# Hybrid DeltaNet, band attention and PEER layer: the triangular inverse grows by four per step, and attention scores of neighbouring key tiles come from one product

## The chip, the cores and the metric

The kernel runs on one core of one Trainium2 chip. The metric is the device time of one launch in microseconds (us), taken as the median of several runs. The engines are TensorE (PE), VectorE (DVE), ScalarE (ACT), GpSimd (POOL) and SyncE (SP). Each works through its own list of instructions strictly in order. They wait for each other through semaphores.

## What is computed

One layer over 1024 prompt frames and 64 sample frames of width 1024: norm, one input projection, two mixers side by side (gated DeltaNet with 4 heads of 128, and softmax attention with 8 heads of 64 over a band of chunks), an output projection, and then a PEER expert mixer. The change touches the two mixers. Of the DeltaNet, this matters:

```python
A = jnp.where(strict, beta[..., :, None] * kk * decay, 0.0)
T = lax.linalg.triangular_solve(eye + A, eye, left_side=True, lower=True, unit_diagonal=True)
u = T @ (v * beta[..., None])
w = T @ (k * (beta * jnp.exp(gc))[..., None])
# then, chunk after chunk:
v_new = u_i - w_i @ S
o = (q_i * jnp.exp(gc_i)[..., None]) @ S + qk_i @ v_new
S = S * jnp.exp(g_last)[..., None, None] + jnp.einsum('bhcd,bhce->bhde', k_dec, v_new)
```

The kernel works in tiles of 128 frames in place of chunks of 64, so for every tile and head it needs the inverse of a unit triangular 128x128 matrix. Of the attention, this matters:

```python
s = jnp.einsum('bnqhd,bnkhd->bhnqk', q, kb) * (D ** -0.5) + rel_bias
p = softmax(s, axis=-1)
out = jnp.einsum('bhnqk,bnkhd->bnqhd', p, vb)
```

## The kernel before

The layer runs as stages one after another: norm and projection (to 438 us of the trace), the mixer (`mix_tiles`, 439 to 1175 us), the second norm and routing (to about 1700 us), and the experts (to the end). All data is fp32.

`mix_tiles` goes through nine token tiles, eight of the prompt (0 to 7) and one of the sample (8). For each tile there are four programs: `front` (convolution, norms, decays, the matrix AT), `core` (the inverse, then the DeltaNet recurrence), `attend` (eight heads of attention) and `finish` (output projection). `run_tiles` interleaves `core(t)`, `attend(t)`, `finish(t - 1)` and `front(t + 1)`. Every engine's list is laid out by hand: a step says `yield <tick>`, and the steps of the four programs are merged by tick, 0 to about 37 per tile. The tick fixes the place in the list and nothing else, and at run time every instruction waits for its semaphores in that order.

The names: X, Y and Z are one PSUM bank each, seen as `X3`, `Y3`, `Z3` with four heads. `T` and `Z` in SBUF hold the growing inverse and its transpose for four heads, `W` a masked product. `heads(out, lhs, rhs)` issues one product for each of the four heads, called a product set here. The inverse starts with 2x2 blocks and doubles the block six times (`lv`, levels 1 to 6). One level is a set `w` (AT with T, into X), a mask on DVE (`W`, out of X), a set `t` (into Y), a set `z` (into X), and two subtractions on DVE (`T`, `Z`). Level 6 has no `t`. `core_tick` puts a level on every fourth tick, the first two earlier. The updated `Z` at the end of a level is needed by the next level's set `w`.

In `attend`, head h has scores `sc` (one product for each key tile in the band, up to five, into `SC`), bias and maximum on DVE (`sm`, `nt`), the exponential on ACT (`exp`), transposes of the probabilities (`pt`), their copy to `probT` (`ptc`, on ACT, but for head 3 on DVE) and the product with the values (`pv`). Keys lie in `kT` in a ring of `KV_RING` = 6 slots.

On ACT, `front` also has two table loads, with the two SiLU steps between them, at tick 15.9, and the steps `sqln`, `rsq` and `csq` at 18.5 to 19.2. They wait for the last group of taps of the convolution on DVE (`tap23`, tick 15.7).

## Time and profile before

| what | value |
|---|---|
| median of 3 runs | 3903.18 us (3896.68 to 3913.41) |
| the profiled execution | 3904.89 us, of which the span of instructions is 3903.1 us |
| mixer, from its first step to its last addition | 439 to 1175 us, 736 us |
| PE busy in the whole span | 84%, DVE 65%, POOL 43%, ACT 28% |
| mean granted PE clock | 0.916 of full speed |
| experts, from about 1700 us | some 2200 us |

The page's own chain of waits covers only the end of the experts, so the mixer is read from other views: the busy times cut at the starts of the nine tiles (the first four transposes of each `core`), and the instructions of each engine in order of time. An engine's idle time says what it waited for. A PE block's own duration overlaps the next block, so its cost is read as the distance from its start to the start of the next one.

### The profile page before, as it was taken

Reading aid. Unit: us, or ns where it says so; the run is one execution under the profiler, and the core shown is the slowest. Engines: PE = TensorE matmul, PEld = TensorE weight load, DVE = VectorE, ACT = ScalarE, POOL = GpSimd, SP = SyncE. Lnnn points to the kernel's source line nnn. Section 1 sums busy time; section 2 is a strip of 40 time slices with the busy share of each in tenths; the row PEclk is TensorE's granted clock in tenths of the full one; section 3 lists DMA queues with packets and bytes.
Section 4 is the critical chain, followed back from the end, with each engine's and each line's share of the span. In section 5 each row is a group of like instructions: output and inputs, shape, how many; then the busy total and the mean of one; then the engine's idle time right before and its main releaser. Section 6 shows DMA issues by size and latency. Waiting matters only on the chain. (4 is left out here: it accounts for less than half of the span.)

```text
span 3903.1 us, 46559 instructions
## 1 busy us (share of the span) xinstructions
PE 3270.4 (84%) x16942; PEld 2491.2 (64%) x16942; DVE 2519.8 (65%) x5627; ACT 1089.3 (28%) x2099; POOL 1697.8 (43%) x1334
## 2 busy tenths in 40 slices
PE   5999688999985877295777998899998999998887
PEld 4888567787764766294555666666666666665554
DVE  3000277767633999895998777777777777776333
ACT  3111234334413111293112222222222222222221
POOL 1000000000000333395677777777777777676553
PEclk7999799999987888597888999999999999999999
DMA  5222301111013000088999999999999999999887
GB/s 144 83 85 83 128 33 52 39 47 58 19 33 120 27 22 11 24 251 282 344 343 366 411 394 390 385 404 392 389 392 396 405 385 397 380 394 353 335 327 251
DMA packets 301089, 914.66 MB, mean 234 GB/s; under 512 B 27846, under 2 KB 111982, under 8 KB 283228
## 3 DMA queue, kind: packets, MB, share of 16 engines
q0 software_dynamic: 167520, 610.29, 40.3%
q1 hardware_dynamic: 133372, 301.79, 22.0%
q8 instruction: 117, 1.92, 0.2%
q14 instruction: 80, 0.66, 0.0%
HBM read 848.84 MB, written 64.32 MB: 234 GB/s over the span
## 5 line engine op out<-in xcount | busy, mean ns | idle before, releaser
L1041 POOL DMA_INDIRECT ex_row_u<-in_u_rows,eid_u x570 | 718.9, 1261 | 353.6 <-DVE ex_dots L1116 234.1
L1047 POOL DMA_INDIRECT ex_row_v<-in_v_rows,eid_v x576 | 711.4, 1235 | 304.4 <-issue 156.2
L1116 DVE CUSTOM_DVE_ANT_0 ex_row_u<-ex_row_u,ex_h2n 128x1024 f32<-128x1024 f32 x576 | 702.1, 1226 | 25.2 <-DMA ex_row_u<-in_u_rows,eid_u 25.0
L1227 PE MATMUL ex_psum_v<-ex_a_hi,ex_v_hi 128*128 128x512 f32 x1024 | 429.6, 420 | 158.8 <-DVE ex_y L1169 141.9
L669 POOL TENSOR_TENSOR rt_w_lo<-rt_w_raw,rt_w_hi 128x1024 fp32r<-128x1024 f32 x16 | 37.6, 2363 | 1198.3 <-ACT rt_w_hi L435 1198.3
L1169 DVE TENSOR_TENSOR ex_y<-ex_y,ex_psum_v 128x512 f32<-128x512 f32 x504 | 340.1, 684 | 218.1 <-PE ex_psum_v L1227 217.8
L1211 PE MATMUL ex_psum_u<-h2d_hi,ex_u_hi 128*128 128x512 f32 x1024 | 411.9, 402 | 29.6 <-PEq L732 23.4
L1227 PE MATMUL ex_psum_v<-ex_a_lo,ex_v_hi 128*128 128x512 f32 x1024 | 417.2, 407 | 0.0
L1195 PE MATMUL ex_psum_g<-ex_row_v,ex_mask 128*32 128x512 f32 x2304 | 326.6, 691 | 108.0 <-ACT ex_mask L1080 92.5
L1227 PE MATMUL ex_psum_v<-ex_a_hi,ex_v_lo 128*128 128x512 f32 x1024 | 415.2, 405 | 0.0
L1211 PE MATMUL ex_psum_u<-h2d_lo,ex_u_hi 128*128 128x512 f32 x1024 | 403.8, 394 | 0.0
L1211 PE MATMUL ex_psum_u<-h2d_hi,ex_u_lo 128*128 128x512 f32 x1024 | 401.1, 392 | 0.0
L1227 PEld LDWEIGHTS ex_psum_v<-ex_a_hi,ex_v_hi 128*128 128x128 f32 x1024 | 202.0, 197 | 288.7 <-DVE ex_y L1169 158.0
L1090 ACT ACTIVATE ex_v_hi<-ex_v_raw 128x2048 fp32r<-128x2048 f32 x64 | 122.7, 1917 | 817.3 <-PE ex_psum_v L1227 817.3
L1148 DVE TENSOR_TENSOR ex_act_f<-ex_act_f,ex_gate 128x512 f32<-128x512 f32 x128 | 88.5, 692 | 354.8 <-ACT ex_act_f L1098 354.8
L1211 PEld LDWEIGHTS ex_psum_u<-h2d_hi,ex_u_hi 128*128 128x128 f32 x1024 | 194.0, 189 | 133.5 <-issue 86.8
L1195 PEld LDWEIGHTS ex_psum_g<-ex_row_v,ex_mask 128*32 128x32 f32 x2304 | 66.1, 119 | 276.7 <-issue 170.2
L1098 ACT ACTIVATE ex_act_f<-ex_psum_u 128x512 f32<-128x512 f32 x128 | 76.5, 598 | 558.7 <-PE ex_psum_u L1211 558.7
L1227 PEld LDWEIGHTS ex_psum_v<-ex_a_hi,ex_v_lo 128*128 128x128 f32 x1024 | 203.0, 198 | 45.5
L1227 PEld LDWEIGHTS ex_psum_v<-ex_a_lo,ex_v_hi 128*128 128x128 f32 x1024 | 202.9, 198 | 39.4
L1211 PEld LDWEIGHTS ex_psum_u<-h2d_hi,ex_u_lo 128*128 128x128 f32 x1024 | 194.2, 190 | 42.7
L1211 PEld LDWEIGHTS ex_psum_u<-h2d_lo,ex_u_hi 128*128 128x128 f32 x1024 | 194.3, 190 | 38.1
(306 smaller groups left out, 5680.2 us busy)
## 6 DMA issues: line engine op xcount, KB each, us to landing
ex_u_raw<-in_u SPq DMA_DIRECT2D x64, 1024.0 KB, 8.0
ex_v_raw<-in_v SPq DMA_DIRECT2D x64, 1024.0 KB, 7.9
gates<-gt_out SPq DMA_DIRECT2D x8, 4096.0 KB, 15.9
ex_gate<-gates SPq DMA_DIRECT2D x64, 512.0 KB, 6.8
mx_pj<-proj SPq DMA_DIRECT2D x9, 1796.0 KB, 7.3
...
```

What stands on the lines that cost most here:

```text
L669: nc.gpsimd.tensor_tensor(w_lo[:, p, :, :], w_raw[:, p, :, :], w_hi[:, p, :, :].bitcast(F32), ALU.subtract).then_inc(w_low, 1)
L1041: nc.gpsimd.indirect_dma_start(row_u[:, r % UR, :], None, u_rows, bass.IndirectOffsetOnAxis(eid_u[:, r:r + 1], 0)).then_inc(u_row[r % UR], 16)
L1047: nc.gpsimd.indirect_dma_start(row_v[:, r % VR, :], None, v_rows, bass.IndirectOffsetOnAxis(eid_v[:, V_TOK[r]:V_TOK[r] + 1], 0)).then_inc( ...
L1090: nc.scalar.activation(v_hi[:, :, :], v_raw[:, :, :], ACT.Copy).then_inc(v_high, 1)
L1098: nc.scalar.activation(act_f[:, i % 2, :], psum_u[:, i % 2, :], ACT.Gelu).then_inc(active, 1)
L1116: nc.vector.tensor_tensor_reduce(row_u[:, r % UR, :], row_u[:, r % UR, :], h2n[:, n % 2, :], 1.0, 0.0, ALU.mult, ALU.add, dots[:, n % 2, r ...
L1148: nc.vector.tensor_tensor(by_block, by_block, gate[:, :, j, :], ALU.mult).then_inc(gated, 1)
L1169: ins = nc.vector.tensor_tensor(y[:, d, :], y[:, d, :], psum_v[:, i % VB, :], ALU.add)
L1195: last = nc.tensor.matmul(psum_g[VQ * q:VQ * (q + 1), half, :], mask[:, k % MR, q, :], row_v[:, (4 * k + q) % VR, half * 512:(half + 1) * ...
L1211: last = nc.tensor.matmul(psum_u[:, i % 2, :], a[:, j, k, :], b[:, k, :], start=(m == 0), stop=(m == 3 * KD - 1))
L1227: last = nc.tensor.matmul(psum_v[:, i % VB, :], a[:, j, d * P:(d + 1) * P], b[:, (s - 1) % 2, j, :], start=(m == 0), stop=(m == 3 * JG - 1))
```

## The change

The inverse now grows by four per step, in three steps (`GROW` = 2, 8, 32: block sizes 2 to 8, 8 to 32, 32 to 128). A step has five sets: `r` (AT with T, into X), masked by DVE to `W`; `v` (W with Z, into Y), copied by ACT to a new tile `V`; `vv` (W with V, into X), added by DVE to `Z` (`U`); `u` (W with the updated Z, into Y), subtracted by DVE (`Z`); and `t`, four transposes of Z into X, copied by ACT to `T`. The last step has no `t`. The steps lie 9.4 ticks apart, with 0.94 ticks from one part to the next. Scores of key tiles that lie in neighbouring ring slots are computed by one product of up to 512 columns. Three of the constant masks are left out of the constants.

```diff
-LEVELS = 7
+GROW = (2, 8, 32)
...
+        def key_runs(slots):
+            runs = []
+            for n, s in enumerate(slots):
+                if runs and runs[-1][1] + runs[-1][2] == s and n != 512 // P:
+                    runs[-1][2] += 1
+                else:
+                    runs.append([n, s, 1])
+            return runs
...
-            early = {1: (1.7, 2.0, 4.2, 4.35), 2: (7.2, 8.4, 10, 11)}
-            return early[s][part] if s in early else 4 * s + part
+            return 1.7 + 0.94 * (10 * s + part)
...
+                for s in range(len(GROW)):
+                    yield core_tick(s, 3)
+                    on(act, cp, t, f"v{s}")
+                    step(ca, f"V{s}", V[:, :, :], Y3, ACT.Copy)
+                    if s < last_grow:
+                        yield core_tick(s, 9)
+                        on(act, cp, t, f"t{s}")
+                        step(ca, f"T{s}", T[:, :, :], X3, ACT.Copy)
...
-                for s in lv:
+                for s in range(len(GROW)):
                     yield core_tick(s, 1)
-                    on(dve, cp, t, f"w{s}")
-                    step(cd, f"W{s}", tt_(W[:, :, :], X3, level(s), ALU.mult))
-                    yield core_tick(s, 3)
-                    if s < lv[-1]:
-                        on(dve, cp, t, f"t{s}")
-                        step(cd, f"T{s}", tt_(T[:, :, :], T[:, :, :], Y3, ALU.subtract))
-                    on(dve, cp, t, f"z{s}")
-                    step(cd, f"Z{s}", tt_(Z[:, :, :], Z[:, :, :], X3, ALU.subtract))
+                    on(dve, cp, t, f"r{s}")
+                    step(cd, f"R{s}", tt_(W[:, :, :], X3, within(2 + s), ALU.mult))
+                    yield core_tick(s, 5)
+                    on(dve, cp, t, f"vv{s}")
+                    step(cd, f"U{s}", tt_(Z[:, :, :], Z[:, :, :], X3, ALU.add))
+                    yield core_tick(s, 7)
+                    on(dve, cp, t, f"u{s}")
+                    step(cd, f"Z{s}", tt_(Z[:, :, :], Z[:, :, :], Y3, ALU.subtract))
...
-                    done(cp, f"w{s}", heads(X3, AT[:, par, :, :], T))
+                        on(pe, ca, t, f"T{s - 1}")
+                    done(cp, f"r{s}", heads(X3, AT[:, par, :, :], T))
                     yield core_tick(s, 2)
-                    on(pe, cd, t, f"W{s}")
-                    if s < lv[-1]:
-                        done(cp, f"t{s}", heads(Y3, Z, W))
-                    done(cp, f"z{s}", heads(X3, W, Z))
+                    on(pe, cd, t, f"R{s}")
+                    done(cp, f"v{s}", heads(Y3, W, Z))
+                    yield core_tick(s, 4)
+                    on(pe, ca, t, f"V{s}")
+                    done(cp, f"vv{s}", heads(X3, W, V))
+                    yield core_tick(s, 6)
+                    on(pe, cd, t, f"U{s}")
+                    done(cp, f"u{s}", heads(Y3, W, Z))
+                    if s < last_grow:
+                        yield core_tick(s, 8)
+                        on(pe, cd, t, f"Z{s}")
+                        for h in range(H_DN):
+                            last = tr(X3[:, h, :], Z[:, h, :], ident)
+                        done(cp, f"t{s}", last)
...
-                        for n, s in enumerate(slots):
-                            last = mm(SC[:, n * P:(n + 1) * P], qT[r, t % 2, h // 2, :], kT[r, h // 2, s, :],
-                                      start=True, stop=True)
+                        for n, s, m in key_runs(slots):
+                            last = mm(SC[:, n * P:(n + m) * P], qT[r, t % 2, h // 2, :],
+                                      kT[r, h // 2, s:s + m, :].rearrange("p s n -> p (s n)"), start=True, stop=True)
```

The change moves instructions at two places that matter below. Both are shown for token tile 6. A PE row names the moving operand and then the one held in the array: `mx_AT` stands for the sets `w` and `r`, `mx_kT,mx_qT` for scores, `mx_prob` for `pt`, `mx_probT` for `pv`, and `mx_wide` for the transposes `qT` and `kT` of `front`.

The first place is the middle of the chain, ticks 12 to 15. PE before (the sets `t` and `z` of level 3):

```order
L2077 MATMUL mx_bank<-mx_kT,mx_qT 128x128 x5
L2088 MATMUL mx_bank<-mx_consts,mx_prob 128x128 x5
L1939 MATMUL mx_bank<-mx_W,mx_Z 128x128 x4
L1939 MATMUL mx_bank<-mx_Z,mx_W 128x128 x4
L2069 MATMUL mx_bank<-mx_vh,mx_probT 128x64 x5
```

PE now (`v`, then scores, `pt`, and `vv` of step 1 somewhat later):

```order
L2111 MATMUL mx_bank<-mx_kT,mx_qT 128x512
L2111 MATMUL mx_bank<-mx_kT,mx_qT 128x128
L2122 MATMUL mx_bank<-mx_consts,mx_prob 128x128 x5
L1960 MATMUL mx_bank<-mx_V,mx_W 128x128 x4
L2103 MATMUL mx_bank<-mx_vh,mx_probT 128x64 x5
```

Behind `pt` of head 2 there now stands the set that reads `mx_V`; before, it was two sets that read `mx_W`, which DVE had written.

ACT at the same place, before:

```order
L1609 ACTIVATE mx_brow<-mx_bank 128x512 [waits mx_front_pe]
L1609 ACTIVATE mx_qg<-mx_grow 128x512 [waits mx_core_dve,mx_core_pe,mx_front_act]
L1609 ACTIVATE mx_probT<-mx_bank 128x640 [waits mx_attend_pe]
L1609 ACTIVATE mx_prob,mx_sums<-mx_prob,mx_ntop 128x640 [waits mx_attend_dve]
L1609 ACTIVATE mx_wide<-mx_pj 128x1024 [waits mx_front_pe,mx_k_kept]
```

and now:

```order
L1622 ACTIVATE mx_brow<-mx_bank 128x512 [waits mx_front_pe]
L1622 ACTIVATE mx_qg<-mx_grow 128x512 [waits mx_core_dve,mx_core_pe,mx_front_act]
L1622 ACTIVATE mx_probT<-mx_bank 128x640 [waits mx_attend_pe]
L1622 ACTIVATE mx_V<-mx_bank 128x512 [waits mx_core_pe]
L1622 ACTIVATE mx_prob,mx_sums<-mx_prob,mx_ntop 128x640 [waits mx_attend_dve]
L1622 ACTIVATE mx_wide<-mx_pj 128x1024 [waits mx_front_pe,mx_k_kept]
```

The copy to `mx_V` stands behind the copy to `mx_probT`, which waits for `pt`.

The second place is where the last part of the inverse begins, ticks 17.5 to 23. PE before (sets `t` and `z` of level 4, `pv`, `w` of level 5, scores, `pt`, `qT`, sets of level 5, `kT`):

```order
L1939 MATMUL mx_bank<-mx_W,mx_Z 128x128 x4
L1939 MATMUL mx_bank<-mx_Z,mx_W 128x128 x4
L2069 MATMUL mx_bank<-mx_vh,mx_probT 128x64 x5
L1939 MATMUL mx_bank<-mx_T,mx_AT 128x128 x4
L2077 MATMUL mx_bank<-mx_kT,mx_qT 128x128 x5
L2088 MATMUL mx_bank<-mx_consts,mx_prob 128x128 x5
L1973 MATMUL mx_bank<-mx_consts,mx_wide 128x128 x4
L1939 MATMUL mx_bank<-mx_W,mx_Z 128x128 x4
L1939 MATMUL mx_bank<-mx_Z,mx_W 128x128 x4
L1978 MATMUL mx_bank<-mx_consts,mx_wide 128x128 x4
```

and now (`pt`, transposes `t` of step 1, `pv`, `r` of step 2, scores, `pt`, `qT`, `kT`, `v`):

```order
L2122 MATMUL mx_bank<-mx_consts,mx_prob 128x128 x5
L2055 MATMUL mx_bank<-mx_consts,mx_Z 128x128 x4
L2103 MATMUL mx_bank<-mx_vh,mx_probT 128x64 x5
L1960 MATMUL mx_bank<-mx_T,mx_AT 128x128 x4
L2111 MATMUL mx_bank<-mx_kT,mx_qT 128x512
L2111 MATMUL mx_bank<-mx_kT,mx_qT 128x128
L2122 MATMUL mx_bank<-mx_consts,mx_prob 128x128 x5
L1994 MATMUL mx_bank<-mx_consts,mx_wide 128x128 x4
L1999 MATMUL mx_bank<-mx_consts,mx_wide 128x128 x4
L1960 MATMUL mx_bank<-mx_Z,mx_W 128x128 x4
```

The set that reads `mx_AT` now stands behind four transposes and `pv`, and `qT` and `kT` stand side by side, where two sets stood between them.

ACT at the same place, before (from the second table load on):

```order
L1647 ACT_TABLE_LOAD
L1609 ACTIVATE mx_prob,mx_sums<-mx_prob,mx_ntop 128x640 [waits mx_attend_dve]
L1609 ACTIVATE mx_ssl<-mx_ssq,mx_consts 128x16 [waits mx_front_dve]
L1609 ACTIVATE mx_rsq<-mx_ssl 128x16 [waits mx_front_act]
L1609 ACTIVATE mx_csq<-mx_cy 128x1024 [waits mx_front_act]
L1609 ACTIVATE mx_qT<-mx_bank 128x512 [waits mx_attend_pe,mx_front_pe]
```

and now:

```order
L1660 ACT_TABLE_LOAD
L1622 ACTIVATE mx_prob,mx_sums<-mx_prob,mx_ntop 128x640 [waits mx_attend_dve]
L1622 ACTIVATE mx_ssl<-mx_ssq,mx_consts 128x16 [waits mx_front_dve]
L1622 ACTIVATE mx_rsq<-mx_ssl 128x16 [waits mx_front_act]
L1622 ACTIVATE mx_csq<-mx_cy 128x1024 [waits mx_front_act]
L1622 ACTIVATE mx_T<-mx_bank 128x512 [waits mx_core_pe]
L1622 ACTIVATE mx_qT<-mx_bank 128x512 [waits mx_attend_pe,mx_front_pe]
```

The copy to `mx_T` stands behind the table loads, the exponential and `sqln`, `rsq` and `csq`.

## Rows read from the trace of the kernel before

**Rows 1.** Busy time by stretch, one per token tile; columns: span, PE, PEld, DVE, ACT, POOL, clock.

```profile
619.60:689.60 70.00, 62.41 (x416) 49.79 (x415) 51.40 (x147) 28.36 (x59) 0.00 (x0) 1.00 0.13 46
...
762.10:839.75 77.65, 73.42 (x497) 61.44 (x494) 54.13 (x147) 31.63 (x59) 0.00 (x0) 0.96 0.13 45
839.75:917.40 77.65, 73.47 (x496) 61.60 (x495) 54.09 (x147) 31.62 (x59) 0.00 (x0) 0.96 0.13 45
917.40:992.80 75.40, 70.50 (x497) 58.49 (x496) 54.02 (x147) 31.52 (x59) 0.00 (x0) 1.00 0.14 47
992.80:1071.10 78.30, 73.45 (x496) 61.58 (x495) 54.24 (x148) 31.56 (x59) 0.00 (x0) 0.96 0.07 19
1071.10:1174.70 103.60, 86.73 (x486) 64.76 (x484) 33.69 (x65) 20.70 (x43) 0.00 (x0) 0.88 0.11 34
```

**Rows 2.** PE in order of time, token tile 6; columns: start, duration, engine, line, operation.

```profile
928.12 3.60 PE L2108 MATMUL mx_bank<-mx_w_out,mx_catT 128*128 128x512 f32 x8
931.55 1.05 PE L1939 MATMUL mx_bank<-mx_W,mx_Z 128*128 128x128 f32 x8
...
946.95 1.06 PE L1939 MATMUL mx_bank<-mx_W,mx_Z 128*128 128x128 f32 x8
947.85 1.06 PE L1939 MATMUL mx_bank<-mx_Z,mx_W 128*128 128x128 f32 x8
...
952.63 1.38 PE L2077 MATMUL mx_bank<-mx_kT,mx_qT 64*128 64x128 f32 x10
953.94 0.77 PE L2088 MATMUL mx_bank<-mx_consts,mx_prob 128*128 128x128 f32 x5
954.54 1.06 PE L1939 MATMUL mx_bank<-mx_W,mx_Z 128*128 128x128 f32 x8
```

**Rows 3.** PE in order of time, token tile 6, where level 5 starts.

```profile
962.15 1.23 PE L2069 MATMUL mx_bank<-mx_vh,mx_probT 128*128 128x64 f32 x10
964.69 1.16 PE L1939 MATMUL mx_bank<-mx_T,mx_AT 128*128 128x128 f32 x8 [1.31 <-DVE mx_Z L1873]
...
968.58 0.66 PE L1973 MATMUL mx_bank<-mx_consts,mx_wide 128*128 128x128 f32 x4 [0.73 <-DVE mx_wide L1811]
...
970.86 0.60 PE L1978 MATMUL mx_bank<-mx_consts,mx_wide 128*128 128x128 f32 x4
971.29 1.23 PE L2069 MATMUL mx_bank<-mx_vh,mx_probT 128*128 128x64 f32 x10
```

**Rows 4.** ACT in order of time, token tile 6.

```profile
954.74 0.70 ACT L1609 ACTIVATE mx_probT<-mx_bank 128x640 f32<-128x640 f32 x1 [0.89 <-PE mx_bank L2088]
...
959.55 1.28 ACT L1643 ACT_TABLE_LOAD   x1 [2.36 <-DVE mx_cy L1791]
...
962.87 1.28 ACT L1647 ACT_TABLE_LOAD   x1
964.17 0.83 ACT L1609 ACTIVATE mx_prob<-mx_prob,mx_ntop 128x640 f32<-128x640 f32 x1
...
965.44 1.04 ACT L1609 ACTIVATE mx_csq<-mx_cy 128x1024 f32<-128x1024 f32 x1
969.27 0.60 ACT L1609 ACTIVATE mx_qT<-mx_bank 128x512 f32<-128x512 f32 x1 [2.79 <-PE mx_bank L1973]
```

**Rows 5.** DVE in order of time, token tile 6.

```profile
956.03 0.68 DVE L1871 TENSOR_TENSOR mx_T<-mx_T,mx_bank 128x512 f32<-128x512 f32 x1
956.63 0.68 DVE L1873 TENSOR_TENSOR mx_Z<-mx_Z,mx_bank 128x512 f32<-128x512 f32 x1
957.23 2.31 DVE L1791 SCALAR_TENSOR_TENSOR mx_cy<-mx_cbuf,mx_conv_w,mx_cy 128x128 f32<-128x128 f32 x8
...
960.56 0.82 DVE L1899 COPY mx_probT<-mx_bank 128x640 f32<-128x640 f32 x1 [0.43 <-PE mx_bank L2088]
```

**Rows 6.** PE in order of time, token tile 4, same place.

```profile
809.41 1.74 PE L1939 MATMUL mx_bank<-mx_T,mx_AT 128*128 128x128 f32 x8 [1.31 <-DVE mx_Z L1873]
811.09 2.50 PE L2077 MATMUL mx_bank<-mx_kT,mx_qT 64*128 64x128 f32 x10
```

More of the change, by code:

```diff
@@ L1273 @@
 C_IDENT, C_ONES, C_TRI, C_STRICT, C_LEVEL = (P * n for n in range(5))
-C_EPS = C_LEVEL + (LEVELS + 1) * P
+C_EPS = C_LEVEL + (2 + len(GROW)) * P
 C_LNQ = C_EPS + 1
@@ L1296, in constants @@
     out[:, C_FLIP:C_FLIP + P] = i + j == P - 1
-    for s in range(LEVELS):
-        b = 1 << s
-        out[:, C_LEVEL + s * P:C_LEVEL + (s + 1) * P] = (i // (2 * b) == j // (2 * b)) & (i // b % 2 == 1) & (j // b % 2 == 0)
-    out[:, C_LEVEL + LEVELS * P:C_LEVEL + (LEVELS + 1) * P] = (i // 2 == j // 2) & (j % 2 == 1) & (i % 2 == 0)
+    pair = i // 2 == j // 2
+    out[:, C_LEVEL:C_LEVEL + P] = pair & (i > j)
+    out[:, C_LEVEL + P:C_LEVEL + 2 * P] = pair & (i < j)
+    for n, b in enumerate(GROW):
+        out[:, C_LEVEL + (2 + n) * P:C_LEVEL + (3 + n) * P] = (i // (4 * b) == j // (4 * b)) & (i // b > j // b)
     k = np.arange(BAND)[None, :]
@@ L1464, in mix_tiles @@
         vh = sb("vh", [P, KV_RING, AT_W])
-        T, Z, W = sb("T", [P, 4, P]), sb("Z", [P, 4, P]), sb("W", [P, 4, P])
+        T, Z, W, V = (sb(n, [P, 4, P]) for n in ("T", "Z", "W", "V"))
         wT, vn, S = sb("wT", [P, 4, P]), sb("vn", [P, 4, P]), sb("S", [P, 4, P])
@@ L1482, in mix_tiles @@
         X3, Y3, Z3 = (b.ap().rearrange("p (h n) -> p h n", h=4) for b in (X, Y, Zb))
-        lv = list(range(1, LEVELS))
+        last_grow = len(GROW) - 1
         fp = Steps(sem("front_pe"), ["conv0", "conv1", "conv2", "gcol", "grow", "brow", "qT", "kT", "normq", "normk",
@@ L1494, in mix_tiles @@
                       "qg", "kbn", "kd", "vb", "AT", "QK"])
-        cp = Steps(sem("core_pe"), ["A"] + [f"{a}{s}" for s in lv for a in ("w", "t", "z")[::1 if s < lv[-1] else 2]] + ["wT", "vn", "o", "ds"])
-        ca = Steps(sem("core_act"), ["wT", "vn", "o", "osq", "oln", "ors"])
-        cd = Steps(sem("core_dve"), ["T0", "T", "Z0", "Z"] + [f"{a}{s}" for s in lv for a in ("W", "T", "Z")[::1 if s < lv[-1] else 2]]
+        cp = Steps(sem("core_pe"), ["A"] + [f"{a}{s}" for s in range(len(GROW)) for a in ("r", "v", "vv", "u", "t")
+                                            if a != "t" or s < last_grow] + ["wT", "vn", "o", "ds"])
+        ca = Steps(sem("core_act"), [f"{a}{s}" for s in range(len(GROW)) for a in ("V", "T") if a == "V" or s < last_grow]
+                   + ["wT", "vn", "o", "osq", "oln", "ors"])
+        cd = Steps(sem("core_dve"), ["T0", "T", "Zp", "Z"] + [f"{a}{s}" for s in range(len(GROW)) for a in ("R", "U", "Z")]
                    + ["oss", "S", "oz", "cat1"])
@@ L1743, in then, with within @@
                 on(dve, steps, t, name)
-            def level(s):
-                return cs[:, C_LEVEL + s * P:C_LEVEL + (s + 1) * P].unsqueeze(1).to_broadcast([P, 4, P])
+            def within(n):
+                return cs[:, C_LEVEL + n * P:C_LEVEL + (n + 1) * P].unsqueeze(1).to_broadcast([P, 4, P])
             ident4 = ident.unsqueeze(1).to_broadcast([P, 4, P])
@@ L1823, in front @@
                 then(fd, t, "decT", tt_(dec[:, :, :], dec[:, :, :], tri.unsqueeze(1).to_broadcast([P, 4, P]), ALU.mult))
-                on(dve, cp, t - 2, f"w{lv[-1]}")
+                on(dve, cp, t - 2, f"r{last_grow}")
                 then(fd, t, "m1", tt_(AT[:, par, :, :], dec[:, :, :], brow[:, :, :], ALU.mult))
@@ L2010, in core @@
                 done(cp, "A", last)
-                for s in lv:
+                for s in range(len(GROW)):
                     yield core_tick(s, 0)
-                    on(pe, cd, t, "Z" if s == 1 else f"Z{s - 1}")
-                    if s == 1:
+                    if s == 0:
+                        on(pe, cd, t, "Z")
                         on(pe, cd, t - 1, "S")
-                    done(cp, f"w{s}", heads(X3, AT[:, par, :, :], T))
+                    else:
+                        on(pe, ca, t, f"T{s - 1}")
+                    done(cp, f"r{s}", heads(X3, AT[:, par, :, :], T))
                     yield core_tick(s, 2)
-                    on(pe, cd, t, f"W{s}")
-                    if s < lv[-1]:
-                        done(cp, f"t{s}", heads(Y3, Z, W))
-                    done(cp, f"z{s}", heads(X3, W, Z))
+                    on(pe, cd, t, f"R{s}")
[12 more added lines that the diff above has]
+                        done(cp, f"t{s}", last)
                 yield 28
-                on(pe, cd, t, f"Z{lv[-1]}")
+                on(pe, cd, t, f"Z{last_grow}")
                 on(pe, fd, t, "vb")
```

4 lines of the change are left out of this document (2 added, 2 removed).

## The prediction

> **What bounds the kernel now.** The change touches the mixer alone, 736 us of the 3903 us. The experts behind it do the same work as before, so what the mixer gains or loses is the result. I cut the busy times at the starts of the nine token tiles and look for the engine that has no time left. It is PE: in tile 6 it is busy for 70.50 of 75.40 us, while DVE has 54.02 and ACT 31.52 [rows 1]. So PE idles 4.9 us in that tile, and two of its waits can be seen in [rows 3]: 1.31 us before the set `w` of level 5, for DVE's `Z`, and 0.73 us before `qT`, for `mx_wide`. The other 2.9 us lie where the change moves nothing (the head and the end of the tile). Tiles 4 and 5 take 77.65 us and tile 7 78.30, at a mean clock of 0.96 instead of 1.00 [rows 1]. In tile 4 the same wait is followed by a set of 1.74 us and scores of 2.50 us, where tile 6 has 1.16 and 1.38 [rows 2, 3, 6]: the clock has fallen from 2.4 to 1.2 GHz for some 6 us. That is worth 77.65 - 75.40 = 2.25 us for a tile.
>
> From this alone, every us of PE work removed is a us gained, and every us that PE waits more is one lost. Both have to be priced.
>
> **PE work removed.** A set of four products takes 0.90 us from start to start (946.95 to 947.85 [rows 2]). Before, levels 1 to 5 have three sets and level 6 two, 17 in all; now three steps have four each, 12. That is 5 x 0.90 = 4.5 us, against two groups of four transposes at 0.43 us (970.86 to 971.29 [rows 3]). The inverse gives 3.6 us per tile.
>
> The scores of one head with five key tiles take 1.31 us (952.63 to 953.94 [rows 2]), 0.26 for each product. They become one product of 512 columns and one of 128. The trace has no score product of that width. The nearest is the output projection, 3.43 us for four of 512 columns (928.12 to 931.55 [rows 2]), 0.86 each. This gives 0.86 + 0.26 = 1.12, a saving of 0.19 us. The other bound is no saving, if the columns alone count. A score product is 0.04 slower than a product of a set (0.26 against 0.90 / 4), and I leave that with the wide one too: 0.90 + 0.26 = 1.16, a saving of 0.15 us for a head and 1.2 us for a tile of eight. This holds for tiles 4 to 6 and about for 2 and 3; in tiles 7 and 8 the ring wraps, three products remain, and I take 0.7 us. Rows and rule part here. The Trainium skill, TensorE: Matmul & The Clock Gate, section Back-to-back issue gap, puts the gap of a matmul at its columns over the clock plus 2.5 ns, so merging would save next to nothing (an estimate by that page: six instructions less, some 0.015 us for a head, 0.1 us for a tile); the tile's sum would then be 1.1 us worse. That no row shows a wide score product keeps both ends open.
>
> PE work removed in a full tile: 3.6 + 1.2 = 4.8 us.
>
> **Waits added.** The chain of the inverse had one hop to another engine and back before each second block; now every block waits for the one ahead of it through DVE or ACT, and the lists are in order. I laid the new order against the rows of tile 6. PE to ACT takes 0.20 us from the end of the block (`pt` gives way at 954.54, ACT starts at 954.74) [rows 2, 4], a copy of 512 columns 0.60, one of 640 columns 0.70 of which 0.6 are seen when another follows [rows 4], a mask or update on DVE 0.6 to 0.7 [rows 5]. Where PE has over 1 us of other blocks between two dependent ones, nothing is lost. These seven places have less:
> - `r` of step 1 waits for `T`. ACT has `ptc` of head 1 ahead of that copy, and it needs the `pt` issued after the transposes. 0.6 (`pt`) + 0.2 + 0.6 + 0.6 = 2.0, covered by `pt` and the `grow` set, 1.5. Wait: 0.5.
> - `vv` of step 1 waits for `V`, and ACT's copy stands behind `ptc` of head 2, whose `pt` is the block just ahead on PE. 0.2 + 0.6 + 0.6, no cover. Wait: 1.45.
> - `u` of step 1 waits for DVE's addition, which stands behind the scores of head 3 and three groups of taps of 1.05 to 1.15 us (eight instructions take 2.31) [rows 5]. Two updates of 0.6 us ahead of them are gone [rows 5]. Wait: 1.15.
> - `pv` of head 3 waits for DVE's copy, 0.82 us [rows 5] and 0.2 to reach it. Two sets of 1.8 us covered it; now four transposes of 0.43. Wait: 0.55.
> - `r` of step 2 waits for ACT's copy to `T`. It stands behind the first table load (1.28), both SiLU steps, the second load (1.28), the exponential of head 4 and `csq` [rows 4]. Before, `csq` ended 965.44 + 1.04 = 966.5, 7.0 us after the last taps (959.5). The last taps now end some 1.4 us earlier, at 958.1, but the exponential has to wait for scores that come later: the copy starts at 966.1 and `r` at about 966.75. By the walk PE is done with `pv` (1.1 us after 962.6, where it began at 962.15 before [rows 3]) at 963.7. Wait: 3.05.
> - `kT` follows `qT` at once and needs ACT to have emptied the bank: 0.2 + 0.6. Wait: 0.85.
> - `vv` of step 2 waits for `V`, behind `ptc`, the decays, the exponential and the copy of `kT` on ACT. Wait: 0.7.
>
> The sum is 8.25 us. The 1.31 and 0.73 us of [rows 3] go, since what they waited for is no longer last. The score saving of head 0 goes into the wait behind it (0.15), and the output block behind the first product set waits 0.05 for DVE. Net: 8.25 + 0.2 - 2.04 = 6.4 us more waiting against 4.8 us less work, so tile 6 becomes 1.6 us longer.
>
> DVE loses 17 - 9 = 8 updates of 0.6 us in each tile, and ACT gets five copies of 0.6. Neither is at its limit, so this counts through the waits above alone. The smaller constants load before the mixer starts, beside the projection, and count nothing.
>
> **The other tiles.** Tiles 4 to 6: +1.6 each, 4.8. Tile 7: its scores save 0.5 less, +2.1. Tile 3 the same as 4 with shorter cover, +1.2. Tile 2 (70.00 us, of which 7.6 idle [rows 1]) has more old waiting at these places, which goes, and the same walk gives +0.5. In tiles 0 and 1 DVE's list decides more than PE's, and it gets shorter: -1 together. Tile 8 has no `front`; ACT has no table loads there, but the copies still stand behind `ptc` and the exponential, and the walk ends where it did before: 0. Sum: +7.6, taken as +7.
>
> **The clock.** Tiles 2 and 6, and tile 3 between, kept 2.4 GHz; tiles 4, 5 and 7 lost it for a while at the wait before level 5 [rows 1, 6]. With 3 us of waiting at that very place and 1 to 2 us just ahead of it, I take it that the clock falls in every tile: three more at 2.25 us, +7. [...]
>
> Together +14 us: 3904.9 + 14 = 3919 for a profiled execution, and since the profiled one lies 1.7 us above the median, **3917 us** for the median.
>
> **Rivals.** (1) The walk holds, the clock doesn't fall more often: 3903 + 7 = 3910 us. For it: tile 6 had 1.31 and 0.73 us of waiting and kept its clock. Against it: the new wait is more than double.
> (2) The waits are hidden and the work counts: if ACT's copies are done in time, each tile gives 4.8 us, some 40 us in the nine: 3863 us. For it speaks that PE is over 93% busy and that ACT is busy for 31.52 of 75.40 us only [rows 1]. Against it: the ACT list shows both copies behind instructions that cannot start earlier. A part of it (the walk too dark by 2 us in a tile) would end near 3895.
> (3) Slower in earnest: the late `r` of step 2 pushes everything behind it (norms, `qkd`, `vb`), and the clock falls twice in a tile, at `u` of step 1 and again at `r`. Then seven tiles pay another 2.25 us, +16: 3933 us. It decides once the waits of 1.45 and 1.15 us before `u` of step 1 are enough for a fall by themselves.
> (4) Scores in one product bring nothing: +1.2 in eight tiles less what lies in waits, 3917 + 8 = 3925 us.
>
> **Numbers.** Forecast 3917: 0.40. Rival 1: 0.22. Rival 2 in full: 0.07, in part 0.12. Rival 3: 0.11. Rival 4: 0.08. The range that leaves out rival 2 in full and the far ends of 3 is 3888 to 3934. A measurement of this kernel can tell about 0.5% (19.5 us) from no change. Faster by more than that is rival 2 in full and a third of its part: 0.12. Slower by more is rival 3 and the upper parts of the forecast and of rival 4: 0.22. The same: 0.66.
>
> **What would show it.** Right: in the middle tiles PE waits for ACT's `mx_T` with some 3 us before the second set on `mx_AT` of the last step, and for `mx_V` with 1.5 us; the PE busy time of a full tile is near 66 us; the tile lasts 76 to 79 us; the mean clock of every tile from 1 to 7 is under 1.00; the mixer ends near 1189 us instead of 1175. Wrong: tiles of 71 us, or waits on `mx_T` of under 1 us (rival 2), or score blocks of 1.3 us (rival 4). It would also be wrong if DVE's taps were late for another reason than their place in the list.

## The result and the profile after

The changed kernel takes 3930.09 us (median of 4 runs, 3924.14 to 3944.62) against 3902.31 us before, a ratio of 1.0079 with a 95% interval of 1.0045 to 1.0112. It is slower by 0.8%, twice what was forecast (+14 us) and inside the range, though +14 us lies below the interval (+18 to +44 us). The profiled execution took 3944.62 us, the slowest of the four. Its mixer ends at 1223.6 us, before at 1175.4, so the whole loss lies there, and more: the rest of that execution is some 8 us shorter. A mixer that is 48 us longer beside a median that is 28 us longer also means that the tiles below are those of a bad execution, and the median one loses less.

Busy time by stretch in the kernel after, for tiles 2, 4, 5, 6 and 7; the columns are those of [rows 1]:

```profile
626.72:705.97 79.25, 69.91 (x353) 50.94 (x351) 47.24 (x139) 30.79 (x64) 0.00 (x0) 0.83 0.12 40
783.43:867.55 84.12, 74.67 (x417) 56.31 (x416) 50.03 (x139) 34.15 (x64) 0.00 (x0) 0.90 0.12 41
867.55:952.19 84.64, 75.25 (x416) 56.54 (x415) 49.94 (x139) 34.15 (x64) 0.00 (x0) 0.90 0.12 41
952.19:1033.77 81.58, 72.20 (x417) 54.50 (x416) 49.95 (x139) 34.15 (x64) 0.00 (x0) 0.94 0.13 43
1033.77:1115.69 81.92, 72.25 (x432) 56.47 (x431) 50.03 (x140) 34.15 (x64) 0.00 (x0) 0.94 0.07 19
```

Every tile is longer: tile 6 takes 81.58 us where it took 75.37, tile 4 84.12 in place of 77.65, tile 2 79.25 in place of 70.00 [rows 1]. In tile 6, 4.5 of the 6.2 us are idle time of PE (4.9 before, 9.4 now). Its busy time rose as well, from 70.5 to 72.2 us, although twelve product sets stand where seventeen stood. The clock column explains that: it reads 0.83 to 0.94 where it read 0.96 to 1.00. DVE went down by 4 us a tile, where eight updates of 0.6 us were to go (4.8).

PE in order of time in tile 6 of the kernel after, from `r` of step 1 to `kT`:

```profile
983.70 1.16 PE L1960 MATMUL mx_bank<-mx_T,mx_AT 128*128 128x128 f32 x8 [0.39 <-ACT mx_T L1622]
...
987.69 1.34 PE L2111 MATMUL mx_bank<-mx_kT,mx_qT 64*128 64x512 f32 x4
988.97 0.76 PE L2122 MATMUL mx_bank<-mx_consts,mx_prob 128*128 128x128 f32 x5
991.01 1.16 PE L1960 MATMUL mx_bank<-mx_V,mx_W 128*128 128x128 f32 x8 [1.28 <-ACT mx_V L1622]
...
994.14 1.16 PE L1960 MATMUL mx_bank<-mx_Z,mx_W 128*128 128x128 f32 x8 [0.91 <-DVE mx_Z L1891]
...
998.18 1.33 PE L2103 MATMUL mx_bank<-mx_vh,mx_probT 128*128 128x64 f32 x10 [0.48 <-DVE mx_probT L1920]
1002.26 1.83 PE L1960 MATMUL mx_bank<-mx_T,mx_AT 128*128 128x128 f32 x8 [2.74 <-ACT mx_T L1622]
1004.01 2.50 PE L2111 MATMUL mx_bank<-mx_kT,mx_qT 64*128 64x512 f32 x4
...
1009.31 1.11 PE L1999 MATMUL mx_bank<-mx_consts,mx_wide 128*128 128x128 f32 x4 [0.69 <-ACT mx_qT L1622]
```

These are the waits that the prediction listed, in its order: 0.39 us for `T` of step 0, 1.28 for `V`, 0.91 for DVE's `Z`, 0.48 for `probT`, 2.74 for `T` of step 1, 0.69 for `qT`. Behind the 2.74 us the next blocks take twice their time: scores last 2.50 us, where the same block lasts 1.34 us a little earlier. That is PE at 1.2 GHz. The views of two stretches that lie wholly in the fall, in tile 5 and in tile 6, have the granted clock at 0.50:

```profile
918.00:934.00 16.00, 15.31 (x54) 11.64 (x54) 6.18 (x17) 4.37 (x9) 0.00 (x0) 0.50 0.37 132
1003.00:1012.00 9.00, 8.31 (x32) 6.42 (x31) 4.28 (x13) 3.10 (x7) 0.00 (x0) 0.50 0.67 236
```

In each of tiles 4 to 7 the clock falls once, in or right behind the wait for `T` of step 1. It stays low for some 17 us in tiles 4 and 5 and for some 10 us in tiles 6 and 7; before, it was 7 us in each of the three tiles that had a fall. The score block's own cost, from its start to that of `pt`, is 1.28 us (987.69 to 988.97); before it was 1.31 [rows 2].

ACT at the same place:

```profile
989.77 0.70 ACT L1622 ACTIVATE mx_probT<-mx_bank 128x640 f32<-128x640 f32 x1 [1.75 <-PE mx_bank L2122]
990.37 0.59 ACT L1622 ACTIVATE mx_V<-mx_bank 128x512 f32<-128x512 f32 x1
...
993.51 1.28 ACT L1656 ACT_TABLE_LOAD   x1 [0.80 <-DVE mx_cy L1812]
...
999.09 0.83 ACT L1622 ACTIVATE mx_prob<-mx_prob,mx_ntop 128x640 f32<-128x640 f32 x1 [0.98 <-DVE mx_ntop L1928]
...
1000.68 1.04 ACT L1622 ACTIVATE mx_csq<-mx_cy 128x1024 f32<-128x1024 f32 x1
1001.63 0.58 ACT L1622 ACTIVATE mx_T<-mx_bank 128x512 f32<-128x512 f32 x1
```

The copy to `V` (990.37) starts behind the copy to `probT`, and PE's set follows at 991.01. The copy to `T` (1001.63) comes behind the exponential and `csq`, and `r` of step 2 follows at 1002.26.

### The profile page after: what moved, and what is told of

Its sections match the earlier page's. It is cut to its first block and busy times, and to the rows that moved or that the text cites. A ratio compares the mean times of both kernels' runs of the same rounds, so it can differ in the third digit from the quotient of the medians.

```text
span 3942.8 us, 45348 instructions
## 1 busy us (share of the span) xinstructions
PE 3283.9 (83%) x16350; PEld 2461.3 (62%) x16350; DVE 2481.5 (63%) x5555; ACT 1112.2 (28%) x2144; POOL 1708.1 (43%) x1334
```

## The experiments

The measure for each is its ratio to the kernel before on the same chip, and the length of a full tile (4 to 7) with its clock. Differences between two changed kernels are of their medians, and the kernel before read 3898 to 3902 us beside them, so they are good to a few us. Each run has one profiled execution, so a count of tiles with a fall comes from a single execution. A fill in these runs is a product set that nobody reads, put in a wait of PE.

### The two parts of the change apart

```diff
-                        for n, s, m in key_runs(slots):
-                            last = mm(SC[:, n * P:(n + m) * P], qT[r, t % 2, h // 2, :], ...
+                        for n, s in enumerate(slots):
+                            last = mm(SC[:, n * P:(n + 1) * P], qT[r, t % 2, h // 2, :], kT[r, h // 2, s, :],
+                                      start=True, stop=True)
```

> The kernel after, with the scores of each key tile in a product of its own again; the inverse stays in steps of four. Theory (the slower mixer comes from the inverse's waits and the clock that falls in them; the wide scores are worth next to nothing, since the trace of after shows 1.28 us for a head where before it was 1.31): the time stays within 5 us of after, about 3930 us, and a head's scores go back to 1.31 us. Rival A (the wide scores save 0.15 us a head, as the prediction had it): 8 to 10 us slower than after, near 3939. Rival B (a long product of 512 columns itself holds up the chain or pulls the clock down): faster than after by 10 us or more.

Measured: 3940.79 us, ratio 1.0099 (1.0083 to 1.0116). That is 11 us above the changed kernel, near rival A's number (3939) and outside the theory's 5 us. But the interval overlaps that of the changed kernel (1.0045 to 1.0112), so this comparison does not tell the theory from rival A. Tile 5 of this run:

```profile
856.41:938.20 81.79, 72.44 (x465) 59.18 (x464) 49.95 (x139) 34.19 (x64) 0.00 (x0) 0.94 0.13 43
```

81.79 us at 0.94, the same as tile 6 of the changed kernel (81.58 at 0.94). The scores' form changes a tile of equal clock by 0.2 us. The other full tiles last 84.9, 81.8 and 82.0 us, so the long tiles come again. Rival B is out. The opposite run settles the size, the wide scores in the kernel before, with the diff's `key_runs` and nothing else:

> The kernel before with one part of the change alone: scores of neighbouring key tiles in one product; the inverse as before, by doubling. Theory (a wide product costs its columns: 1.28 us for a head against 1.31): 0.03 us x 8 heads in the five full tiles, so 0 to 3 us faster than before, inside the interval, about 3898. Rival (0.15 us a head, as the prediction took it): 7 to 9 us faster, near 3891. Rival B (the wide product has a cost of its own in the clock): slower than before by 5 us or more.

Measured: 3899.98 us, ratio 0.9998 (0.9986 to 1.0010). A gain of 7 to 9 us would be 0.9977 to 0.9982, outside the interval, so the rival is out. With the 1.28 against 1.31 us of the trace, the wide score product is worth 0.03 us a head, 0.2 us a tile, and the loss belongs to the inverse.

### The long wait, filled and taken away

First, three sets are put into the wait of 2.74 us:

```diff
                     else:
+                        for _ in range(3 if s == 2 else 0):
+                            heads(Y3, W, Z)
                         on(pe, ca, t, f"T{s - 1}")
```

> The kernel after, with three more sets of four products, whose result nobody reads, issued on PE right ahead of the wait for ACT's copy to T in step 2, in every tile (2.7 us of extra PE work in a wait of 2.74 us). Theory (it is the clock that falls in this wait that costs most of the difference, some 4.5 us in each tile): the clock stays at or near 1.00 in the tiles 1 to 7, and the kernel is 20 to 35 us faster than after although it does more, 3895 to 3910. Rival A (the waits themselves are the loss and the clock is a side effect that costs little): no faster than after, 3930 or a few us more. Rival B (the clock falls from the waits of 1.28 and 0.91 us that come before it): the clock still falls, now at those waits, and the gain is under 10 us.

Measured: 3908.37 us, ratio 1.0024 (1.0012 to 1.0035): 22 us faster than the changed kernel, with 2.7 us more PE work in every tile. Tiles 5 to 7 of this run (tile 4 is like 5 and 7, 77.78 us at 1.00):

```profile
838.02:915.73 77.71, 70.68 (x440) 53.74 (x439) 49.87 (x139) 34.02 (x64) 0.00 (x0) 1.00 0.13 45
915.73:999.61 83.88, 78.20 (x441) 60.66 (x440) 49.86 (x139) 34.02 (x64) 0.00 (x0) 0.90 0.12 41
999.61:1077.56 77.95, 70.74 (x456) 55.52 (x455) 49.90 (x140) 34.03 (x64) 0.00 (x0) 1.00 0.07 20
```

and PE at the wait in tile 5:

```profile
884.02 1.33 PE L2105 MATMUL mx_bank<-mx_vh,mx_probT 128*128 128x64 f32 x10 [0.48 <-DVE mx_probT L1920]
885.18 2.90 PE L1960 MATMUL mx_bank<-mx_Z,mx_W 128*128 128x128 f32 x24
888.09 1.16 PE L1960 MATMUL mx_bank<-mx_T,mx_AT 128*128 128x128 f32 x8
889.18 1.34 PE L2113 MATMUL mx_bank<-mx_kT,mx_qT 64*128 64x512 f32 x4
```

The short wait of 0.48 us ahead is still there, the 24 records of the fill (twelve products, two records each) run to the moment at which `r` could start anyway, and the scores behind it take 1.27 us. Three of the tiles 4 to 7 are at 1.00 and last 77.7 to 78.0 us. Tile 6 lost its clock earlier and lasts 83.9 us. There the set behind the wait for `V` takes 2.08 us where it takes 1.16 at full clock, and the clock stays low for some 17 us:

```profile
954.55 2.08 PE L1960 MATMUL mx_bank<-mx_V,mx_W 128*128 128x128 f32 x8 [1.28 <-ACT mx_V L1622]
```

This is rival B's mechanism, in one full tile of four; the gain of 22 us says that it is the smaller part. So 77.8 us is the length of a changed tile with all its waits and a full clock, and what the changed kernel has above it (3.8 to 6.8 us in tiles 4 to 7) is the clock.

Second, the wait itself is taken away, by moving one ACT instruction (`T` of step 1, from tick 19.56 to 18.2):

```diff
-            return 1.7 + 0.94 * (10 * s + part)
+            return {(1, 9): 18.2}.get((s, part), 1.7 + 0.94 * (10 * s + part))
```

> The kernel after, with one ACT instruction per tile moved: the copy to T of step 1 goes to tick 18.2, ahead of the exponential of head 4, sqln, rsq and csq, instead of behind them (19.56). Theory: the wait of PE before the set r of step 2 falls from 2.74 us to under 0.5, the clock falls in fewer tiles, and the kernel gets 20 to 40 us faster than after, 3890 to 3910. Rival A (only the wait goes, the clock falls as before): 2.3 us in each of eight tiles, near 3912. Rival B (the exponential and the norms that now come later take the place of the copy): the time stays at 3925 to 3930, with a new wait before qT or pt.

Measured: 3898.54 us, ratio 0.9988 (0.9975 to 1.0001), 31 us faster than the changed kernel (35 by the ratios). Tiles 5 and 7:

```profile
836.47:912.41 75.94, 67.96 (x417) 50.98 (x416) 49.78 (x139) 34.18 (x64) 0.00 (x0) 1.00 0.13 46
...
988.34:1072.03 83.69, 78.14 (x432) 61.96 (x431) 49.94 (x140) 34.25 (x64) 0.00 (x0) 0.86 0.07 18
```

and four of PE's waits in tile 5:

```profile
875.29 1.16 PE L1960 MATMUL mx_bank<-mx_V,mx_W 128*128 128x128 f32 x8 [1.28 <-ACT mx_V L1622]
...
882.46 1.33 PE L2103 MATMUL mx_bank<-mx_vh,mx_probT 128*128 128x64 f32 x10 [0.48 <-DVE mx_probT L1920]
...
887.63 0.66 PE L1994 MATMUL mx_bank<-mx_consts,mx_wide 128*128 128x128 f32 x4 [0.92 <-DVE mx_wide L1832]
888.97 0.66 PE L1999 MATMUL mx_bank<-mx_consts,mx_wide 128*128 128x128 f32 x4 [0.69 <-ACT mx_qT L1622]
```

The wait for `T` is gone, the others stand as they were, and 0.92 us have moved to `qT`, which needs `mx_wide` (a part of rival B). The full-clock tile is 76.0 us (tiles 4 to 6), 1.8 shorter than with the wait. Tile 7 fell, again behind the 1.28 us for `V`, and its clock stayed low for some 24 us. One ACT instruction in another place undoes the whole loss: the theory's number, and more than the 2.3 us per tile of rival A.

Third, the same place in the kernel before, where PE waits 1.31 us [rows 3]. One set fills it:

```diff
+                    if s == 5 and t + 1 < NT:
+                        on(pe, fa, t + 1, "brow")
+                        heads(Z3, AT[:, par, :, :], AT[:, par, :, :])
                     on(pe, cd, t, "Z" if s == 1 else f"Z{s - 1}")
```

> The kernel before, with one more set of four products (0.9 us, its result read by nobody) on PE ahead of the set w of level 5 in tiles 0 to 7, in the wait of 1.31 us there. Theory (PE's idling at this place lets the clock fall in three tiles, and a fall costs 2.25 us there): the clock stays at 1.00 in tiles 4, 5 and 7, those tiles take 75.4 us like tile 6, and the kernel is 4 to 9 us faster than before, near 3893, though it does more. Rival (the clock falls for another reason): no change or 1 to 4 us slower, and the clock still falls in tiles 4, 5 or 7.

Measured: 3894.05 us, ratio 0.9982 (0.9969 to 0.9994). Tiles 5 and 7:

```profile
838.77:914.14 75.37, 71.42 (x505) 59.37 (x503) 53.99 (x147) 31.52 (x59) 0.00 (x0) 1.00 0.13 46
989.51:1065.12 75.61, 71.41 (x504) 59.36 (x503) 54.18 (x148) 31.46 (x59) 0.00 (x0) 1.00 0.08 20
```

At 1.00 and 75.4 to 75.6 us, as tile 4 (75.44), where tiles 4 and 5 took 77.65 and tile 7 78.30 [rows 1]. The gain of 6 us is the theory's. In the old kernel too, the fall of the clock came from this wait, and it cost 2.25 us in tiles 4 and 5 and 2.7 in tile 7. Fourth, the same wait made longer there, by a DVE instruction of 1.2 us ahead of the subtractions of level 4:

```diff
+                    if s == 4 and t < PT:
+                        nc.vector.tensor_tensor(past_k[:, :, :].rearrange("p a n -> p (a n)"), head_gain[:, :],
+                                                head_gain[:, :], ALU.mult)
                     if s < lv[-1]:
                         on(dve, cp, t, f"t{s}")
```

> The kernel before, with one more DVE instruction of 1.2 us (a product into a buffer that nobody reads) ahead of the subtractions of level 4 in tiles 0 to 7. PE then waits about 2.5 us in place of 1.31 before the set w of level 5. Theory (what made the change slower is a wait of 2.7 us at this place, and the clock that falls in it, not the new sets themselves): the eight waits cost 10 us, the clock now falls in all of tiles 1 to 7 and for longer, 10 to 20 us more, so 3920 to 3932 us. Rival (the wait costs its own length and no more): 3908 to 3912, with the clock at 1.00 in the tiles that had it before.

Measured: 3908.06 us, ratio 1.0025 (1.0014 to 1.0037), +10 us. PE's wait in tile 5, and tiles 2, 3, 4 and 6:

```profile
887.37 1.16 PE L1942 MATMUL mx_bank<-mx_T,mx_AT 128*128 128x128 f32 x8 [2.45 <-DVE mx_Z L1876]
```

```profile
613.99:686.26 72.27, 65.38 (x416) 52.50 (x415) 52.56 (x148) 28.34 (x59) 0.00 (x0) 0.95 0.12 44
686.26:758.74 72.48, 66.64 (x456) 54.19 (x455) 53.85 (x148) 29.73 (x59) 0.00 (x0) 1.00 0.14 48
758.74:838.96 80.22, 74.84 (x497) 62.88 (x496) 55.29 (x148) 31.62 (x59) 0.00 (x0) 0.94 0.12 43
...
917.75:996.49 78.74, 73.44 (x496) 61.58 (x495) 55.23 (x148) 31.62 (x59) 0.00 (x0) 0.96 0.13 44
```

The wait is 2.45 us in tiles 4 to 7; it is 1.91 us in tile 2 and 2.14 in tile 3. The clock now falls in tiles 2 and 6 too, but not in tile 3. In tiles 5, 6 and 7 it costs what it cost before (78.74 is 75.37 + 1.1 of wait + 2.25). In tile 4 it costs 3.7 us, and there the clock stays low for some 10 us in place of 7. The theory's 20 to 30 us did not come; the sum is the rival's, though its clock was to stay as before, and it did not. So a long wait by itself brings the fall more often, and makes it longer in one of four tiles.

The long falls of the changed kernel (a further 1.5 to 4.5 us per tile) were seen in every full tile only where the long wait stands together **with** the short ones of 1.28, 0.91 and 0.48 us ahead of it. With the short ones alone (the filled run and the one with `T` early) one full tile in four has such a fall and the others keep 1.00. This fits a joint effect, but does not show it: the long wait is 2.74 us in the changed kernel and 2.45 here, and no run keeps the 2.74 us without the short ones.

### The short waits taken away as well

Five parts of the chain are moved in the lists: `T` of step 0 and `V` of step 1 ahead of the `ptc` that held them, the addition of step 1 ahead of two groups of taps, `T` of step 1 as before, and `v` of step 2 between `qT` and `kT`.

```diff
-            return 1.7 + 0.94 * (10 * s + part)
+            return {(0, 9): 9.7, (1, 3): 13.7, (1, 5): 15.2, (1, 9): 18.2, (2, 2): 22.2}.get(
+                (s, part), 1.7 + 0.94 * (10 * s + part))
```

> The kernel after, with five parts of the chain moved in the lists: copy to T of step 0 to tick 9.7 (ahead of ptc of head 1), copy to V of step 1 to 13.7 (ahead of ptc of head 2), the addition U of step 1 to 15.2 (ahead of the last two groups of taps), copy to T of step 1 to 18.2 (ahead of the exponential of head 4), and the set v of step 2 to 22.2 (between qT and kT). Theory: the waits of 0.39, 1.28, 0.91, 2.74 and 0.69 us go or shrink under 0.5 each, the clock stays up, and what is left is the PE work that was removed, 3.6 to 3.9 us in each tile: 3865 to 3885 us, faster than before by 0.5 to 1%. Rival A (the moved steps delay the front's norms and the attention as much): no better than e4, 3900 or above. Rival B (the clock falls as often as before the change): 3880 to 3900.

Measured: 3886.05 us, ratio 0.9968 (0.9955 to 0.9980), faster than before, but 11 us above the theory's middle (3875), just outside its range and inside that of rival B (the clock falls as often as before). In tile 6 PE's two remaining waits of the inverse, and the tile:

```profile
950.59 1.33 PE L2103 MATMUL mx_bank<-mx_vh,mx_probT 128*128 128x64 f32 x10 [0.48 <-DVE mx_probT L1920]
954.00 2.07 PE L1960 MATMUL mx_bank<-mx_T,mx_AT 128*128 128x128 f32 x8 [2.08 <-ACT mx_T L1622]
```

```profile
907.60:984.77 77.17, 71.72 (x417) 54.84 (x416) 49.51 (x139) 34.02 (x64) 0.00 (x0) 0.93 0.13 45
```

The waits of 0.39, 1.28, 0.91 and 0.69 us are gone and the 0.48 stands, but 2.08 us for `T` have come back, with a fall of the clock behind it. All of tiles 1 to 7 have a fall (0.93 to 0.96), so rival B was right on the clock. PE arrives earlier now, and ACT cannot: the two table loads with the SiLU between them hold it. The next runs go at this place. The first fills the wait with two sets (as above, `range(2 ...)`), with the five moves:

> The five moves, with ACT still making the copy, and two more sets of four products (1.8 us, read by nobody) on PE in the 2.08 us that it waits for T in step 2. Theory (wait and clock are two separate costs there): the wait stays, the clock stays at 1.00, and each tile from 2 to 7 gets 2 to 3 us shorter than with the moves alone, 3866 to 3875 us. Rival (the clock fell from the waits before, 0.48 us and less, and the fill does not help): 3884 to 3890.

Measured: 3883.39 us, ratio 0.9957 (0.9940 to 0.9973). Tile 6:

```profile
899.28:974.23 74.95, 69.59 (x433) 52.86 (x432) 49.49 (x139) 34.01 (x64) 0.00 (x0) 1.00 0.14 47
```

1.00 and 74.95 us, 2.2 less than without the fill, as the theory had it. Every tile from 1 to 7 is at 1.00 in this profile. So the falls of the run before cost 0.9 to 2.2 us in tiles 4 to 7, less than in the changed kernel. The median is 8 us above the theory's range all the same and next to the rival's (3884 to 3890). In the profiled executions the mixer ends 11 us sooner than in the run before, but the medians differ by 3 and the intervals overlap. The fill's effect on the tiles is shown, a gain of the whole kernel is not. The second run lets DVE make the copy to `T`, with the five moves and without the fill (the semaphore lines are left out):

```diff
+                    if s == 1:
+                        yield 17.9
+                        on(dve, cp, t, f"t{s}")
+                        step(cd, f"Tc{s}", nc.vector.tensor_copy(T[:, :, :], X3))
```

> The five moves of the run with all moved, and the copy to T of step 1 made by DVE, right behind its copy to probT of head 3, in place of ACT. Theory (in that run PE still waited 2.08 us for T, since ACT is held by the two table loads and the SiLU steps between them, and the clock fell there to 1.2 GHz for some 10 us): the wait falls under 0.3 us, the clock stays up in most tiles, a full tile takes 71 to 73 us, and the kernel gets to 3855 to 3870 us. Rival A (the wait moves to qT, which needs the norms and so the same ACT steps): 0.5 to 1 us per tile is all that goes, 3875 to 3882. Rival B (the clock falls just the same at other waits): 3870 to 3882.

Measured: 3881.22 us, ratio 0.9950 (0.9934 to 0.9966). The theory's time was wrong. Both rivals have this number, and the profile shows both: the wait moved to `qT` (rival A), and the clock still fell in tiles 5, 6 and 7 (0.93, 0.98, 0.98; rival B). PE, then DVE, then ACT in tile 6:

```profile
958.38 0.93 PE L1998 MATMUL mx_bank<-mx_consts,mx_wide 128*128 128x128 f32 x4 [2.20 <-DVE mx_wide L1832]
```

```profile
947.76 2.05 DVE L1812 SCALAR_TENSOR_TENSOR mx_cy<-mx_cbuf,mx_conv_w,mx_cy 128x128 f32<-128x128 f32 x7
...
955.84 1.23 DVE L1827 TENSOR_TENSOR mx_wide<-mx_pj,mx_rsq 128x1024 f32<-128x1024 f32 x1 [1.56 <-ACT mx_rsq L1622]
957.10 1.23 DVE L1832 TENSOR_TENSOR mx_wide<-mx_wide,mx_head_gain 128x1024 f32<-128x1024 f32 x1
```

```profile
949.83 1.28 ACT L1656 ACT_TABLE_LOAD   x1 [1.76 <-DVE mx_cy L1812]
951.12 1.48 ACT L1622 ACTIVATE mx_cy<-mx_cy 128x1536 f32<-128x1536 f32 x1
952.51 0.61 ACT L1622 ACTIVATE mx_zs<-mx_pj 128x512 f32<-128x512 f32 x1
953.14 1.28 ACT L1660 ACT_TABLE_LOAD   x1
954.44 0.83 ACT L1622 ACTIVATE mx_prob<-mx_prob,mx_ntop 128x640 f32<-128x640 f32 x1
...
955.59 0.22 ACT L1622 ACTIVATE mx_rsq<-mx_ssl 128x16 f32<-128x16 f32 x1
```

The wait for `T` is gone, and 2.20 us stand before `qT`. The chain can be read off: the last taps end at 949.8, then table load, SiLU, SiLU, table load, exponential, `rsq` (955.59), then two DVE steps, and `qT` starts at 958.38, 8.6 us after the taps. This is work of `front`, and PE now reaches it early. That leads to two last runs, both with `T` on DVE and the five moves. One fills this wait:

```diff
+                    if s == 2:
+                        yield 21.55
+                        heads(Y3, AT[:, par, :, :], T)
+                        heads(Y3, AT[:, par, :, :], T)
```

> As the run with T on DVE, with two more sets of four products (1.8 us, read by nobody) on PE in the 2.2 us that it waits before qT. Theory (what is left is the front's chain, which nothing on PE shortens, and the clock): the wait's end does not move, the clock stays at 1.00, a full tile takes 74.5 us, and the kernel is 5 to 12 us faster than with T on DVE alone, 3870 to 3876, about as the run with moves and fill (3883). Rival (the clock falls at other places too): within 3 us of the run without the fill, 3881.

Measured: 3877.40 us, ratio 0.9946 (0.9930 to 0.9962). Tile 6:

```profile
904.18:978.66 74.48, 69.38 (x432) 52.81 (x431) 50.10 (x140) 33.56 (x63) 0.00 (x0) 1.00 0.14 47
```

74.48 us at 1.00, where without the fill it was 74.80 at 0.98. The medians differ by 4 us and the ratios by 1.6, with intervals that overlap, so a gain of the whole kernel is not shown, and the theory's 5 to 12 us did not come. The other run puts useful sets there in place of a fill: `R` of step 2 ahead of the norms on DVE, `v` ahead of `qT`, `V` and `vv` between `qT` and `kT`.

```diff
+            {..., (2, 1): 19.05, (2, 2): 21.55, (2, 3): 21.65, (2, 4): 22.2}
```

> As the run with T on DVE, and four parts of step 2 moved: the mask R to tick 19.05 (ahead of the norms on DVE), the set v to 21.55 (ahead of qT), the copy to V to 21.65 and the set vv to 22.2 (between qT and kT). Nothing is added or left out. Theory (in the run with T on DVE, PE waits 2.2 us before qT for the norms of the front, whose chain goes taps, table load, SiLU, table load, rsq, two DVE steps; a set ahead of qT takes 0.9 us of that wait, and one behind it the 0.7 us before kT): a full tile takes 73 to 74 us, the clock falls less often, 3868 to 3878 us. Rival (the front's chain sets the tile's length, wherever the sets stand): a tile of 74.5 us and 3878 to 3884.

Measured: 3868.06 us, ratio 0.9916 (0.9897 to 0.9934). Tile 6 (tile 5 lasts as long):

```profile
902.35:975.45 73.10, 67.57 (x417) 51.05 (x415) 50.09 (x140) 33.60 (x63) 0.00 (x0) 1.00 0.14 48
```

73.10 us at 1.00, against 75.37 before. The theory's numbers came (73 to 74 us, 3868 to 3878). The run has the arithmetic of the change, each product and mask of it, nothing extra, and is 0.8% faster than the old kernel, where the order first tried is 0.8% slower. One copy, that to `T` of step 1, has gone from ACT to DVE.

## Why the prediction was right, and where it was not

**What bounds the mixer.** PE, and each us of waiting on it: right. Each experiment moved the time through PE's waits or its clock.

**Work removed.** The inverse's 3.6 us hold: set and transposes have the pitch they had. (PE's busy time was to be near 66 us; at full clock it is 67.96, since the scores gave 1.0 less and the record lets a block that is followed by a wait last some 0.2 us longer, which it now does at six more places. In the changed kernel itself it is 72.2, with the clock.) The scores' 1.2 us were wrong: 0.03 us a head in place of 0.15, 0.2 us a tile. The step that failed was to scale from the output projection and to leave the 0.04 us by which a score product is slower with each product; the wide one is slower too. Its 128 and 512 columns together need 1.28 us. The Trainium skill, TensorE: Matmul & The Clock Gate, section Back-to-back issue gap, gives, in its formula for a matmul by itself, 2.5 ns beside the columns, which is some 0.015 us a head, an estimate by that page; the trace has twice that, and is much nearer to the formula than to my term. This was rival 4 (+8 us), and the score blocks of 1.3 us that the prediction named as its sign are there.

**Waits added.** The term that was worked out most closely was right, place by place: 0.5, 1.45, 1.15, 0.55, 3.05, 0.85 and 0.7 us were written down, and the trace has waits of 0.39, 1.28, 0.91, 0.48, 2.74, 0.69 and, in tile 5 of the filled run, where the clock was full, 0.38. A wait in the record begins at the modelled end of the block ahead, which is later than the start that I counted from. From start to start, as in the working, `V` is 991.01 - 988.97 less 0.60 for `pt` = 1.44 (forecast 1.45), and `T` of step 1 is 1002.26 - 998.18 less 1.07 for `pv` = 3.01 (forecast 3.05). The filled run gives the tile with these waits and a full clock, 77.8 us; the forecast was 75.4 + 1.6 = 77.0. The 1.0 us that the scores did not give explains the difference within 0.2 us.

**The clock.** Right in kind: it fell in every tile. Wrong in size: three more falls at 2.25 us were 7 us. In the profiled execution the changed tiles 4 to 7 lie 6.3, 6.8, 3.8 and 4.1 us above 77.8, where the tiles before had 2.25, 2.25, 0 and 2.9 above 75.4. That alone is +14 in four tiles. The early tiles and the last were mis-sized too: tiles 0 to 3 and 8 together are 27 us longer in this execution, where the sum had +0.7 for their waits and 4.5 for two falls of the clock. Tile 3 shows what that is: it grew by 5.0 us, and with a full clock, in the filled run (73.89 us), by 1.4, near the forecast's 1.2. Of the median's +28, adding the scores' 7 to 8 us to the forecast of +14 gives +22; that the rest is the clock is inferred, since only this slow execution was profiled. The price of a fall was taken from rows in which one wait of 1.31 us stands ahead of it and the clock stays low for some 7 us.

The runs give a price by length, each against the same tile at full clock: some 7 us of low clock cost 2.2 to 2.8 us, some 10 us 3.7 to 4.1, some 17 us 6.1 to 6.8, and some 24 us about 7.5. In the run with the five moves a fall of 6 to 10 us cost less, 0.9 to 2.2.

The Trainium skill, TensorE: Matmul & The Clock Gate, section HAM oscillation, tells of a kernel in which PE idles for some 3 to 5 us of DMA wait after each burst, and the clock falls again each time. The waits here are shorter, 1.3 to 2.7 us, and the trace has falls all the same: in the changed kernel in all of tiles 1 to 7, while in the old kernel and in the run with the longer wait single tiles were spared.

**The rivals.** That ACT is busy for only 31 of 75 us was the reason for rival 2. It says nothing: what counts is where in its list an instruction stands, and the run with one instruction moved shows 31 us for it.

Rival 3 (3933) and rival 4 (3925) came nearer to 3930 than the forecast, and both lie inside the measured interval. The direction was right for the reason given; that the time is still in the range is partly luck, since it is there by the ends that these two rivals gave the range. Rival 3 had the clock fall twice in a tile, at `u` of step 1 and at `r`. In tiles 4 to 7 each falls once, at `r`, and for longer. Its trigger is real, though: in tile 6 of the filled run and tile 7 of the run with `T` early the clock falls behind the wait for `V`. Of the other signs, the waits on `mx_T` and `mx_V` and a clock under 1.00 in all of tiles 1 to 7 came; a tile of 76 to 79 us did not (79 to 85 in tiles 2 and 4 to 7), nor a mixer that ends near 1189 us (1223.6).
